# A four-layer two-group backbone on eight cores: layer 0's prompt MLP half on shared weight tiles, neighbourhood scores in six packed tiles

**Profile.** The page is one execution under the profiler, slowest core; times in us unless marked ns, Lnnn a source line. Parts: engine busy times, 40 slices in busy tenths (PEclk is TensorE's granted clock), DMA queues, the critical chain, the costliest instruction groups (busy, mean ns, idle before and its releaser), DMA issues.

```text
span 2353.6 us, 39425 instructions; the slowest of 8 cores (2344.8 to 2353.6 us)
## 1 busy us (share of the span) xinstructions
PE 2234.4 (95%) x13916; PEld 1103.4 (47%) x14170; DVE 1172.6 (50%) x1864; ACT 1093.2 (46%) x1751; POOL 483.6 (21%) x781
## 2 busy tenths in 40 slices
PE   2799999999998999999999999999999999999999
PEld 1364444445544555454444544444554446544444
DVE  2545545544448533544546445574554763345443
ACT  3745464442336467643235456553242665753111
POOL 3111212311115410211122211141111331001000
PEclk9899999999999999999999999999999999999999
DMA  9956988897643774679783786688775155453444
GB/s 206 148 98 123 159 137 134 139 156 120 106 78 60 125 124 73 110 135 162 112 153 56 115 145 120 107 132 145 118 127 95 23 93 93 74 105 72 81 72 116
DMA packets 89167, 267.80 MB, mean 114 GB/s; under 512 B 18192, under 2 KB 23696, under 8 KB 88976
## 3 DMA queue, kind: packets, MB, share of 16 engines
q0 software_dynamic: 76544, 245.17, 63.4%
q1 hardware_dynamic: 12432, 20.09, 2.6%
HBM read 492.41 MB, written 11.67 MB: 214 GB/s over the span
## 4 chain that ended last, share of the span: by engine, by line
PE 87%; issue 3%; DVE 3%; ACT 3%; DMA 2%; POOL 1%; DVEq 0%; ACTq 0%; POOLq 0%
PE psall L729 86%; DMA arena<-ada_w 1%; DVE NT L775 1%; ACT arena L753 1%; ACT RS L753 1%; DVE arena L775 1%; PE psall L737 1%; DVE yT L775 0%; ACT SQ L753 0%; ACT hT L753 0%; DMA WC<-even_w_out 0%; POOL RT L764 0%; DVE arena L764 0%; DMA WC<-mlp_w 0%; POOL hT L801 0%
## 5 line engine op out<-in xcount | busy, mean ns | idle before, releaser
L729 PE MATMUL psall<-arena 128*128 128x512 bf16 (+8 forms) x4930 | 762.3, 303 | 14.7 <-DVE arena L764 5.1
L753 ACT ACTIVATE arena<-psall 128x512 bf16<-128x512 f32 (+5 forms) x666 | 407.4, 626 | 676.8 <-PE psall L729 653.5
L729 PE MATMUL psall<-hT,WC 128*128 128x512 bf16 x2520 | 602.0, 385 | 24.6 <-DVE arena L775 5.4
L775 DVE SCALAR_TENSOR_TENSOR yT<-psall,mod,yT 128x512 f32<-128x512 f32 x480 | 359.0, 749 | 434.9 <-PE psall L729 426.8
L729 PEld LDWEIGHTS psall<-arena 128*128 128x128 bf16 (+2 forms) x4984 | 363.2, 97 | 399.7 <-issue 67.4
L729 PE MATMUL psall<-hT,arena 128*128 128x512 bf16 x2010 | 460.8, 380 | 6.1 <-ACT hT L753 2.6
L775 DVE SCALAR_TENSOR_TENSOR arena<-psall,arena 128x512 bf16<-128x512 f32 x384 | 264.4, 689 | 373.2 <-ACT arena L753 369.0
L729 PEld LDWEIGHTS psall<-hT,WC 128*128 128x128 bf16 x2608 | 249.4, 99 | 312.9 <-issue 47.3
L729 PE MATMUL psall<-arena,WC 128*128 128x512 bf16 x1364 | 320.1, 381 | 10.6 <-DMA WC<-even_w_out 2.8
L729 PEld LDWEIGHTS psall<-hT,arena 128*128 128x128 bf16 x2072 | 198.7, 98 | 235.7 <-issue 10.2
L729 PEld LDWEIGHTS psall<-arena,WC 128*128 128x128 bf16 x1408 | 132.7, 98 | 158.4 <-issue 13.8
(11 more groups left out here) (95 smaller groups left out, 1203.2 us busy)
## 6 DMA issues: line engine op xcount, KB each, us to landing
WC<-mlp_w POOLq DMA_DIRECT2D x128, 512.0 KB, 6.6
arena<-mlp_w POOLq DMA_DIRECT2D x128, 512.0 KB, 6.7
WC<-ada_w POOLq DMA_DIRECT2D x76, 512.0 KB, 7.9
WC<-even_w_in POOLq DMA_DIRECT2D x36, 512.0 KB, 9.0
arena<-ada_w POOLq DMA_DIRECT2D x20, 512.0 KB, 20.7
WC<-even_w_out POOLq DMA_DIRECT2D x16, 512.0 KB, 6.6
WC<-odd_w_in POOLq DMA_DIRECT2D x16, 512.0 KB, 8.3
WC<-odd_w_out POOLq DMA_DIRECT2D x16, 512.0 KB, 5.5
```

What stands on the lines that cost most here:

```text
L729: h.matmul(R(out), lhsT=R(lhsT), rhs=R(rhs), start=start, stop=stop, skip_group_check=skip))
L753: return lambda h: h.activation(out=R(out), in_=R(in_), func=func, **kw)
L775: P.add("dve", [lambda h: h.scalar_tensor_tensor(out=R(out), in0=R(in0), scalar=scalar, in1=R(in1), op0=op0, op1=op1)], reads, writes, vdu ...
```

**Starting point.**

| what | before |
|---|---|
| times of three runs, us | 2357.21, 2418.38, 2636.38 |
| the profiled execution: its time, us | 2355.14 |
| its span on the slowest core, us | 2353.6 |
| spans of the 8 cores, us | 2344.8 to 2353.6 |
| VectorE busy, us (share of span) | 1172.6 (50%) |
| ScalarE busy, us (share of span) | 1093.2 (46%) |
| HBM read, MB | 492.41 |
| TensorE waits for a DMA of ada_w, us | 14.6 |
| TensorE's longest single wait, us (at the start) | 16.9 |

**Reference program.**

```python
for l in range(DEPTH):                       # 4 layers
    ...                                      # modulation vectors from ada_w[l]
    hp = modulate(yp, norm1_g[l], sh1p, sc1p)
    hs = modulate(ys, norm1_g[l], sh1s, sc1s)
    if l % 2 == 0:
        # prompt: short conv || dense attention; sample: short conv || neighbourhood attention,
        # 8 heads of 64, keys in a window of 8 rows x 16 columns, and 256 cached keys
        att_s = na_latent(qs, k_s, vs, cache_na_k[:, i], cache_na_v[:, i], na_rpb[i])
        ...
    else:
        ...                                  # pooling || latent attention
    yp = yp + g1p * mix_p
    ys = ys + g1s * mix_s
    yp = yp + g2p * sq_relu_mlp(modulate(yp, ...), mlp_w1[l], mlp_w2[l])   # hidden 4096
    ys = ys + g2s * sq_relu_mlp(modulate(ys, ...), mlp_w1[l], mlp_w2[l])
```

**Change tried.**

- In layer 0 the prompt MLP's first two quarters stay where they were; its last two go to a new group `mP0b`, planned over the sample MLP, and use the same weight tiles as the sample MLP, which takes its quarters in the order 2, 3, 0, 1.
- The grid scores of each head pair and half are packed: two PSUM tiles for each column block, one with two key groups (480 of 512 columns in each bank), one with one. With the two tiles of cached keys that makes six tiles for eight. They are issued in twos, with one exponential for each tile, and the matmuls with the values come after.
- The scheduler adds 0.1 us where TensorE changes between the 64-row pairs and other matmuls, and the pairs' own estimate loses 0.106 us. Some other estimated durations of the scheduler rise.
- The constants `CF` and `ZN` are new values.

```diff
+    SWITCH = 0.1
...
+            if e == "pe" and nd.half != half:
+                dur += self.SWITCH
+                half = nd.half
...
-CF = dict(t0=-15.3, cP0=2.2, cS0=129.5, hPa=30.0, hPb=46.3, aBa=-14.1, aBb=60.5, aCa=100.4, aC=0.9, hS0=80.5,
...
+CF = dict(joint=(0,), jPa=65.5, jPb=0.418, t0=17.4, cP0=16.5, cS0=139.0, hPa=3.6, hPb=69.4, aBa=-10.2, aBb=43.3,
...
-            return P.add("pe", fns, reads, writes, dur / 2 + 0.106 if par else dur, key=key)
+            return P.add("pe", fns, reads, writes, dur / 2 if par else dur, key=key, half=par)
...
+            def tile(src, n):
+                if both is None or n not in both:
+                    w = wtile(WR if both is None else both["res"], src[l, n[1]])
+                    if both is None:
+                        return w
+                    both[n] = w
+                return both[n]
+            for pos, qd in enumerate(quarters):
+                K = (k0 + pos) * 8
+                share = both is not None and qd in both["quarters"]
...
+                    w = tile(w1, (1, qd * 4 + t)) if share else wtile(WR, w1[l, qd * 4 + t])
...
+        def mlp_first(l):
+
+            pb = mlp_bufs(GP, l)
+            mlp(GP, l, False, pb, (0, 1), None, False)
+            return pb
+
+        def mlp_joint(l, pb):
+            sbufs = mlp_bufs(GS, l)
+            both = {"res": sbufs[3], "quarters": (2, 3)}
+            P.grp = "mP%db" % l
+            mlp(GP, l, False, pb, (2, 3), both)
+            P.grp = "mS%d" % l
+            mlp(GS, l, False, sbufs, (2, 3, 0, 1), both)
...
-            RG = [[(0, 0, 8, 0, 4), (1, 0, 8, 0, 0), (2, 4, 8, 1, 0)], [(1, 8, 12, 0, 8), (2, 8, 16, 1, 4), (3, 8, 16, 1, 0)]]
+            RG = [[[(0, 0, 8, 0, 4), (2, 4, 8, 1, 0)], [(1, 0, 8, 0, 0)]], [[(2, 8, 16, 1, 4), (1, 8, 12, 0, 8)], [(3, 8, 16, 1, 0)]]]
...
-                    work = [("c", c, 0) for c in range(2)] + [("r", rg, b) for rg in RG[hf] for b in range(2)]
-                    for n, (kind, rg, b) in enumerate(work):
...
+                    for n in range(3):
+                        k0 = hk + hf + n / 3.0
+                        tiles = [Tl(P, P.banks, 2, [0, 2]) for _ in range(2)]
+                        probs = [Tl(P, Pr) for _ in range(2)]
...
+                        b = n - 1
+                        for t, pack in enumerate(RG[hf]):
+                            s_, p_ = tiles[t], probs[t]
+                            ks = k0 - 0.35 + t * 0.001
+                            o, its = 0, []
+                            for (c, r0, r1, u, i0) in pack:
+                                w = (r1 - r0) * 40
+                                its += [(s_[:, a * 512 + o:a * 512 + o + w].rearrange("p (r x) -> p r x", x=40),
+                                         kT[hv[a], j, kvt(c, b) * 128:kvt(c, b) * 128 + 128],
+                                         qs(a, j)[:, r0:r1, b * 24:b * 24 + 40], True, True) for a in range(2)]
+                                o += w
+                            MMG(its, [bk[c // 2][j] for (c, r0, r1, u, i0) in pack] + [bq[hf][j]], [s_.b], par=True, key=ks)
...
+                            ACT(two(p_[:], 0, o), two(s_[:], 0, o), AF.Exp, [s_.b], [p_.b], key=ks + 0.01)
...
+            if l in CF["joint"]:
+                pb = []
+                group("mP%d" % l, lambda: pb.append(mlp_first(l)))
+                group("mS%d" % l, lambda: mlp_joint(l, pb[0]))
...
+            lb = P.work("mS%d" % l) + P.work("mP%db" % l) + (P.work("aP%d" % (l + 1)) if l + 1 < depth else 0.0)
+            spans["mP%db" % l] = (t + CF["jPa"], t + lb * CF["jPb"])
```

More of the change, by code:

```diff
@@ L109 @@
     __slots__ = ("id", "engs", "fns", "kind", "deps", "key", "dur", "tiles", "eng", "pos", "fin", "grp",
-                 "sem", "cnt", "nbytes", "alloc", "np", "succ", "ready", "done", "waits", "reps", "q0")
+                 "sem", "cnt", "nbytes", "alloc", "np", "succ", "ready", "done", "waits", "reps", "q0", "half")
 class Prog:
@@ L161, in join, with add @@
         jn.key, jn.grp, jn.tiles, jn.alloc, jn.deps = self.key, self.grp, [], None, set(prior)
-        jn.reps = None
+        jn.reps, jn.half = None, False
         self.nodes.append(jn)
         return jn
-    def add(self, engs, fns, reads, writes, dur, kind="op", key=None, sem=None, nbytes=0):
+    def add(self, engs, fns, reads, writes, dur, kind="op", key=None, sem=None, nbytes=0, half=False):
         nd = Node()
@@ L172, in add @@
         nd.grp = self.grp
-        nd.tiles, nd.alloc = [], None
+        nd.tiles, nd.alloc, nd.half = [], None, half
         deps = set()
@@ L216 @@
     DMA_RATE = 0.28e6
-    LEAD = 12.0
+    SWITCH = 0.1
     def place(self, spans):
@@ L290, in schedule @@
         ndone = [0]
+        half = False
         def released(s):
@@ L557 @@
 CPN = sum(n for _, n in CPK)
-CF = dict(t0=-15.3, cP0=2.2, cS0=129.5, hPa=30.0, hPb=46.3, aBa=-14.1, aBb=60.5, aCa=100.4, aC=0.9, hS0=80.5,
[L561 to L565, removed]
+CF = dict(joint=(0,), jPa=65.5, jPb=0.418, t0=17.4, cP0=16.5, cS0=139.0, hPa=3.6, hPb=69.4, aBa=-10.2, aBb=43.3,
+          aCa=86.6, aC=0.775, hS0=79.9, aS=(0, 2.4, 9.4, 12.0), mPa=(-2.0, 14.7, -16.0, 16.3),
+          mPb=(1.168, 0.9, 0.864, 1.064), aA=0.396, mS=(0.1, -12.7, 0.1, 9.8), aPa=(120.0, -29.8, 17.1, -20.1),
+          aPb=(0.942, 0.74, 0.877, 0.42), aB=0.427)
+ZN = dict(conv=(0, 1, 2, 3, 4, 5, 6, 7), mP=((4, 5, 6, 7), (0, 1, 2, 3, 4, 5, 6, 7), (5, 6, 7), (4, 5, 6, 7)),
+          mS=((0, 1, 2, 3, 4, 5, 6, 7), (2, 3, 4, 5, 6, 7), (5, 6, 7), (3, 4, 5, 6, 7)), pool=(4, 5, 6, 7),
+          out=(3, 4, 5, 6, 7), u=(0, 1, 2, 3, 4, 5, 6, 7), ada=(4, 5, 6, 7), tr=(2, 3, 4, 5, 6, 7))
 def build(depth=4):
@@ L772, in TS, with STT @@
             P.add(eng, [fn], reads, writes, vdur(fsize(out), eng) + 0.06, key=key)
-        def STT(out, in0, scalar, in1, op0, op1, reads, writes, key=None):
+        def STT(out, in0, scalar, in1, op0, op1, reads, writes, key=None, more=0.0):
             P.add("dve", [lambda h: h.scalar_tensor_tensor(out=R(out), in0=R(in0), scalar=scalar, in1=R(in1), op0=op0, op1=op1)],
-                  reads, writes, vdur(fsize(out)) + 0.06, key=key)
+                  reads, writes, vdur(fsize(out)) + 0.06 + more, key=key)
         def RECIP(out, in_, reads, writes, key=None):
@@ L807, in SHIFT @@
             P.add(("act", "dve", "pool"), {"act": [fa], "dve": [fv], "pool": [fv]}, reads, writes,
-                  {"act": act_dur(out, v, None), "dve": vdur(n, "dve", True) + 0.06, "pool": vdur(n, "pool") + 0.3}, key=key)
+                  {"act": act_dur(out, v, None), "dve": vdur(n, "dve", True) + 0.2, "pool": vdur(n, "pool") + 0.3}, key=key)
         def DMA(q, pairs, reads, writes, sem, out=False, key=None):
@@ L908, in norm @@
                 P.add(("dve", "pool"), {"dve": [f], "pool": [f]}, [sq[0].b, sq[1].b], [sq[0].b],
-                      {"dve": vdur(512, "dve", True), "pool": 0.75}, key=key)
+                      {"dve": vdur(512, "dve", True), "pool": 1.3}, key=key)
                 MMG([(pt[:], ones[:], sq[0][:], c == 0, c == 3)], [sq[0].b, bconst], [pt.b], key=key)
@@ L928, in norm, with mlp_bufs @@
                 STT(tm[:], yT[:, kc, blk(tb)], Asc[:, l, kc, m:m + 1], r, ALU.mult, ALU.mult,
-                    [by[tb][kc], bmw, br], [tm.b], key=key)
+                    [by[tb][kc], bmw, br], [tm.b], key=key, more=0.1)
                 SHIFT(grid(hT[:, kc, blk(tb)]) if blocks else hT[:, kc, blk(tb)], rows(tm[:]) if blocks else tm[:],
                       mod[:, l, sh0 + kc, m:m + 1], ALU.add, [tm.b, bmw], [bh[tb][kc]], key=key)
-        def mlp(G, l, last):
-            P.key = 0.0
+        def mlp_bufs(G, l):
             nb = len(G.tbs)
@@ L946, in mlp @@
             WR = ar.ring(4, (128, 8, 256), BF16, "WB") if G.name == "S" else WC
+            return hid, bhid, msk, WR, zone
+        def mlp(G, l, last, bufs=None, quarters=(0, 1, 2, 3), both=None, end=True, k0=0):
+            nb = len(G.tbs)
+            hid, bhid, msk, WR, zone = bufs if bufs is not None else mlp_bufs(G, l)
             m = G.m
-            for qd in range(4):
-                hq, bhq = hid[qd % 2], bhid[qd % 2]
+            def tile(src, n):
[8 more added lines that the diff above has]
+                share = both is not None and qd in both["quarters"]
+                hq, bhq = hid[pos % 2], bhid[pos % 2]
                 for t in range(4):
-                    P.key = qd * 8 + t
-                    w = wtile(WR, w1[l, qd * 4 + t])
+                    P.key = K + t
+                    w = tile(w1, (1, qd * 4 + t)) if share else wtile(WR, w1[l, qd * 4 + t])
                     for k, tb in enumerate(G.tbs):
@@ L961, in mlp @@
                             STT(hq[:, jj, k * 512:(k + 1) * 512], pt[:], 0.0, mk[:], ALU.is_gt, ALU.mult, [pt.b, mk.b], [bhq[jj][k]])
-                P.key = qd * 8 + 4
+                P.key = K + 4
                 ws = {}
@@ L966, in tile_ @@
                     if nq not in ws:
```

(59 more changed lines are left out.)

**Estimate beforehand.** The prediction took TensorE, busy 95% of the span, to bound the kernel. From 2357 us it took 4 for shared tiles, 16 for row changes and 5 for waits under the new order: 2332 us, range 2304 to 2360.

**Outcome.** Run time went down by 1.1%.

| | before | after |
|---|---|---|
| times, us | 2357.09, 2357.21, 2418.38, 2636.38 | 2329.84, 2329.86, 2330.15, 2333.03 |
| span of the profiled execution, slowest core, us | 2353.6 | 2330.5 |
| spans of the 8 cores, us | 2344.8 to 2353.6 | 2311.5 to 2330.5 |

The ratio is 0.9888, with a 95% interval of 0.9864 to 0.9912: 26 us off 2357 us, faster, and by less than 2%. Two of the executions before (2418.38 and 2636.38 us) fell in a slower state that the chip shows in some executions of any of these kernels; the ratio leaves them out.

What follows compares the result with a forecast made beforehand.

Steps and rivals of the forecast that it cites:

- The waits and the new order: TensorE's waits across the kernel: the new order of work should take some 5 us more of them.
- some 15 us of waits from 180 to 500 us: Layer 0, where the prompt MLP half moves: TensorE is already dense, leaving about 15 us of waits.
- The row changes: Score tiles in both neighbourhood layers: 80 fewer episodes of 64-row matmuls, at 0.2 us each, save 16 us.
- twelve matmuls that hold TensorE 1.95 us: Score matmuls: twelve of 160 columns take 1.95 us instead of about 0.8; 0.4 us lost per tile, perhaps half row change.
- The shared tiles: Layer 0's MLP: 16 fewer loads of 512 KB weight tiles, credited 4 us since TensorE runs at 94% and 99% beside DMA.
- The other side: Neighbourhood stage: too little TensorE work to fill waits, and the re-planned start loses, for 2410 us; slower by over 2%: 0.04.
- The sum of 25 us: Whole kernel: the terms of 4, 16 and 5 us taken off 2357 us, giving 2332 us.
- The idle time of 119 us: Whole span: TensorE is busy 95%, so about 119 us idle, and whatever hides inside its busy time, can be won.

**Why the prediction was right in its sum and wrong in its terms.**

**The main cause: a new order whose plan has longer estimates for a norm's operations.** The gain is 26 us (ratio 0.9888). The larger part, 15 to 16 us, needs three raised estimates in the scheduler, for the sum of squares, the scaling and the shift of a norm. With new constants alone the kernel took 0.9993 of before; with the constants and these three estimates 0.9929 (0.9909 to 0.9948), with eight score tiles and no shared tiles. The kernel after with only these estimates put back took 2345.9 us (one time) for 2330. Of the ten kernels measured, the four with the old estimates took 2346 us or more and the six with the raised ones 2344 or less. The old estimates were short for these shapes. The three operations in the trace of before (busy us, mean ns of one, idle time before them and what ended it):

```profile
L775 DVE SCALAR_TENSOR_TENSOR NT<-yT,A,RS 128x512 f32<-128x512 f32 x184 | 147.8, 840 | 27.7 <-ACT RS L753 17.2 <-POOL hT L801 6.9 <-ACT hT L753 2.8
...
L801 DVE TENSOR_SCALAR hT<-NT,mod 128x512 bf16<-128x512 f32 x12 | 7.4, 618 | 1.2
...
L907 POOL TENSOR_TENSOR SQ<-SQ 128x512 bf16<-128x512 bf16 x41 | 53.4, 1302 | 57.5 <-ACT SQ L753 45.1 <-DVE arena L764 8.8 <-POOL hT L801 3.1
```

The plan had 0.75 us for the last, 0.75 for the first and 0.48 for the second; now it has 1.30, 0.85 and 0.62. With the old estimates back in the kernel after, TensorE's waits on a median core rose from 60.8 to 74.5 us and its time at 1.2 GHz from 23.9 to 44.4 us.

By which wait the estimates work is only in part shown. A plan that believes a sum of squares done 0.55 us too early puts TensorE's matmul with it too early, and an engine in strict order waits; but from before to after the waits for GpSimd's sums did not fall. Waits of TensorE on core 3 before and after (what waited, for whom: us in total, times, longest; L775 and L780 are the same line of the program):

```profile
PE psall L729 <- DVE arena L775: 13.9, 20, 4.1
PE psall L729 <- POOL SQ L907: 7.7, 5, 5.3
...
PE psall L734 <- POOL SQ L912: 8.0, 2, 6.6
PE psall L734 <- DVE arena L780: 6.4, 9, 1.4
```

What fell are waits for VectorE's tiles of the MLP and of attention (arena, over all lines 20.9 to 12.1 us on a median core). With the new constants, raising the estimates took these from 15.1 to 8.8 us on a median core, and the waits for GpSimd's sums from 11.5 to 8.0. VectorE does the norm's scaling, and part of its sums and shifts, in one queue with those tiles, so short estimates there would plan the tiles too early; that is an argument, and no run separates the three estimates. The scheduler also chooses an engine by them: GpSimd did 41 of the sums before and 37 after. Nor was it run whether they would bring this with the old constants: the new constants may have been chosen for them.

**The waits and the new order, put at 5 us, were the term that failed.** The prediction saw some 15 us of waits from 180 to 500 us (11 on a median core with all records), took a third of what lay in view and passed over the raised estimates. With the new constants and scheduler costs alone (eight score tiles, no shared tiles) the kernel took 2340.5 us, one time, some 14 us off before. Of the 17 us of waits that a median core lost, 3 lay between 130 and 400 us; 12 lay in three short stretches where norms stand between two stages (950 to 1050 us: 2.7 to 0.4; 1530 to 1650: 2.7 to 0.1; 1840 to 1960: 8.8 to 1.2). In the first two before waited for a shift that ScalarE does, in the third mostly for VectorE's tiles. Around the first two, 140 us in all, the kernel after keeps TensorE busy 7.2 us longer than the same kernel with the old estimates. And the prediction left the clock out. A wait can cost more than itself here: after one of 2.2 us, in the kernel after with the old estimates, the granted clock fell to half, and eight matmuls took 2.66 us where 1.73 is their time at the full clock. From before to after a median core won 17 us of waits and, by estimate, 7 us more by the clock.

**The row changes, put at 80 x 0.2 = 16 us, were right in price by luck, and too many.** In the traces a turn to 64-row matmuls costs 0.10 us and the turn back 0.11 (28.2 us for 270 changes before), so the 0.2 us for both was right. The way to it was not: it took twelve matmuls that hold TensorE 1.95 us for twelve of 160 columns, which would need 0.8 us, and halved the 0.4 us that it saw lost in each score tile. By single records only two of the twelve have 160 columns, and the twelve need about 1.2 us; the 0.8 us that is lost spreads over three turns. And 270 changes became 176: 47 turns fewer, not 80, because the scheduler still puts other matmuls between two score tiles (74 turns in the two neighbourhood stages after, where pairs that always stand together would make 48), and before some tiles already stood together (120 turns for 128 tiles). At changes TensorE won 11 us (28.2 to 17.1) where the term says 16. The Trainium skill's page "TensorEngine Tiling (Array Packing)", section Tiling Modes, says that a change of tiling mode drains TensorE and gives no price; the trace fits it, with 0.10 us lost at each change.

**That this gain would reach the end held only together with the order.** With the six packed tiles alone, before's order kept, the row changes cost 10 us less and the kernel took 0.9994 of before. Waits rose by 5 us on a median core, among them 1.2 and 3.3 us for sums of squares at the end of layer 1 with a lower clock after them, and the median span fell by 4 us only. In the new order the same packing is worth 12 us (2342 to 2344 us with eight tiles, 2330 with six). With the plan's cost of a row change taken out, packing and sharing together were worth some 4 us (ratio 0.9913 with them, 0.9929 without, intervals overlapping).

**The shared tiles, put at 4 us, brought nothing that can be measured.** Without them the kernel took 2326 to 2333 us, ratio 0.9893 for 0.9888. They take 16.8 MB off the HBM reads and bring the DMA share from 400 to 600 us from 0.86 to 0.59, but TensorE is busy there 198.6 us of 200 without them and 197.5 with them, and a median core of before waits 0.1 us in all from 400 to 640 us. A busy DMA beside an engine that doesn't wait for it is no price.

**The other side** (2410 us, too little work to fill the neighbourhood stage) did not come: with half of the prompt MLP gone from it, TensorE was busy 258.5 us from 130 to 400 us, and that core's waits there sum to 11.5 us; a median core has 8.4, and 11.1 before.

**The sum of 25 us was right by luck, because errors cancelled.** Three terms of 4, 16 and 5 us were in truth about 0, 12 and 14: the order was put too low by 9, the others too high by 8. The idle time of 119 us that it started from was too high as well, by the missing records of that core; a core with all records shows 100 us.

**What to carry to other kernels.**

When a program plans the order of engines from estimated durations, hold each estimate against the trace's mean for that operation first: three that were short by 0.1 to 0.55 us were worth some 15 us here beside new constants, as much as the change of the computation or more. A saving on the busiest engine is not yet a gain; run it alone, and look where the waits went, which may be a layer away. Before counting an engine's idle time, compare its matmul records with its weight loads.

**What the hardware showed that was not expected.**

- A change between pairs of 64-row matmuls and 128-row ones costs TensorE 0.10 to 0.11 us each way; 270 of them took 28 us of the kernel before.
- The sum of two 128x512 bf16 tiles took 1.30 us on GpSimd and 0.44 us on VectorE, three times as long. The Trainium skill's page "GPSIMD Engine Reference", section 3.1 Elementwise — side-by-side cycle accounting, has a ratio of 1.96 for 2048 float32 elements; for this shape and type the measurement is the one to plan with.
- TensorE's granted clock fell from 2.4 to 1.2 GHz after a single wait of 2.2 us (at 1561.9 us in the kernel after with the old estimates), and in the kernel before, at 238 us on core 3, after three waits of 1.0, 0.7 and 0.5 us with a few matmuls between them.
